# Two projections whose first two units are multiplied by turns inside the residual

**Trace summary.** The page is one execution under the profiler, slowest core; times in us unless marked ns, Lnnn a source line. Parts: engine busy times, 40 slices in busy tenths (PEclk is TensorE's granted clock), DMA queues, the critical chain, the costliest instruction groups (busy, mean ns, idle before and its releaser), DMA issues.

```text
span 2606.4 us, 42702 instructions
## 1 busy us (share of the span) xinstructions
PE 2465.9 (95%) x17695; PEld 2275.5 (87%) x17695; DVE 1748.0 (67%) x2801; ACT 1336.2 (51%) x2372; POOL 236.0 (9%) x247
## 2 busy tenths in 40 slices
PE   3779999899998999999999998999999999999999
PEld 2679899899997788888888887988888989989999
DVE  6867666777887776567666667665655565665664
ACT  2335556555444555455544555555565554644454
POOL 0001120210002000000000003111110020121100
PEclk7889999999999999999999998999999999999999
DMA  9966656569996687678656763433334534444462
GB/s 320 384 232 194 194 187 202 187 202 302 295 297 189 177 243 212 193 222 242 190 184 190 194 188 124 157 114 124 116 118 135 173 113 146 146 130 128 136 190 98
DMA packets 506591, 493.14 MB, mean 189 GB/s; under 512 B 15063, under 2 KB 480366, under 8 KB 506126
## 3 DMA queue, kind: packets, MB, share of 16 engines
q1 hardware_dynamic: 506398, 490.42, 60.3%
HBM read 488.28 MB, written 2.10 MB: 188 GB/s over the span
## 4 chain that ended last, share of the span: by engine, by line
PE 80%; DVE 10%; ACT 5%; DMA 3%; issue 2%; POOL 1%; SPq 0%; DVEq 0%; ACTq 0%
PE bank L474 19%; PE bank L457 15%; PE bank L459 14%; PE bank L458 14%; PE bank L476 10%; DVE acc L1627 2%; DVE wl L1597 2%; DMA araw<-in_w_ada_dram 2%; ACT wh L1043 1%; PE bank L880 1%; PE bank L977 1%; PE bank L854 1%; PE bank L650 1%; PE bank L437 1%; DVE t L1970 1%
## 5 line engine op out<-in xcount | busy, mean ns | idle before, releaser
L1597 DVE TENSOR_TENSOR wl<-wraw,wh 128x512 fp32r<-128x512 f32 x1464 | 1039.5, 716 | 784.9 <-ACT wh L1043 781.1
L1043 ACT ACTIVATE wh<-wraw 128x512 fp32r<-128x512 f32 x1464 | 917.9, 630 | 1150.9 <-PE bank L459 758.3
L457 PE MATMUL bank<-ah,wh 128*128 128x256 f32 (+1 forms) x3488 | 1029.7, 295 | 24.6 <-DVE wl L1597 14.4
L459 PE MATMUL bank<-ah,wl 128*128 128x256 f32 (+1 forms) x3488 | 997.6, 286 | 0.0
L458 PE MATMUL bank<-al,wh 128*128 128x256 f32 (+1 forms) x3488 | 994.9, 285 | 0.0
L457 PEld LDWEIGHTS bank<-ah,wh 128*128 128x128 f32 x3488 | 665.4, 191 | 60.6 <-issue 21.8
L458 PEld LDWEIGHTS bank<-al,wh 128*128 128x128 f32 x3488 | 663.8, 190 | 3.5 <-issue 1.2
L459 PEld LDWEIGHTS bank<-ah,wl 128*128 128x128 f32 x3488 | 664.1, 190 | 0.0
L474 PE MATMUL bank<-pair,wh 128*128 128x512 f32 x1408 | 495.3, 396 | 8.4 <-DVE pair L1702 4.9
L476 PE MATMUL bank<-pair,wl 128*128 128x256 f32 x1408 | 395.8, 281 | 0.0
L474 PEld LDWEIGHTS bank<-pair,wh 128*128 128x128 f32 x1408 | 265.6, 189 | 70.4 <-DVE pair L1702 9.1
(11 more groups left out here) (349 smaller groups left out, 2198.4 us busy)
## 6 DMA issues: line engine op xcount, KB each, us to landing
araw<-in_w_ada_dram SPq DMA_DIRECT2D x192, 512.0 KB, 5.1
wraw<-in_w_ffn_in_dram SPq DMA_DIRECT2D x176, 512.0 KB, 5.3
wraw<-in_w_in_dram SPq DMA_DIRECT2D x74, 1024.0 KB, 6.2
wraw<-in_attn_w_in_dram SPq DMA_DIRECT2D x48, 1024.0 KB, 5.2
wraw<-in_gla_w_in_dram SPq DMA_DIRECT2D x48, 1024.0 KB, 5.4
wraw<-in_w_ffn_out_dram SPq DMA_DIRECT2D x40, 1024.0 KB, 5.4
wraw<-in_w_out_dram SPq DMA_DIRECT2D x16, 1024.0 KB, 7.2
wraw<-in_attn_w_out_dram SPq DMA_DIRECT2D x16, 1024.0 KB, 5.4
```

Of the source, the lines that this page charges most:

```text
L457: pe.e.matmul(out(j), wh, ah(kt), start=first(j, i), stop=False, skip_group_check=True)
L459: m = pe.e.matmul(out(j), wl, ah(kt), start=False, stop=last(j, i), skip_group_check=True)
L1043: act.e.activation(k.wh[:, s % RING, :], src, ACT.Copy).then_inc(k["high_made"], 1)
L1597: dve.e.tensor_tensor(k.wl[:, r, :], src, k.wh[:, r, :].bitcast(F32), ALU.subtract).then_inc(k["low_made"], 1)
```

**Starting point.**

| what | value |
|---|---|
| median of 3 runs | 2603.48 us (2603.37 to 2607.73) |
| profiled execution, own time | 2607.73 us |
| its span | 2606.4 us |
| TensorE busy | 2465.9 us, 95% |
| VectorE busy | 1748.0 us, 67% |
| ScalarE busy | 1336.2 us, 51% |
| attention residual | about 1604 to 1632 us of the span |
| gla residual | about 2116 to 2150 us of the span |

**Task.**

```python
def second_block(x, meta_tokens, ...):
    h = jnp.concatenate([meta, x], axis=1)            # 272 x 2048
    for i in range(DEPTH_2):                          # 0: attention, 1: gla
        y = rmsnorm_2(h, pre_norm[i])
        if i % N_MIXERS == 0:
            y = attention_mixer(y, attn_w_in, ...)    # y @ w_in (2048 x 6144), rope, softmax, @ w_out
        else:
            y = gla_mixer(y, gla_w_in, ...)           # y @ w_in (2048 x 6144 + 32 low-rank columns), scan, @ w_out
        h = h + rmsnorm_2(y, post_norm[i])            # the residual
    return h[:, N_META:]
```

**Patch.** In both projections the first two units are now multiplied inside the residual, two eighths of the one and two of the other by turns. The weights of the two units are loaded in that order, in pieces of four row tiles of each. The splits of eighths 4 to 13 are made inside the residual's loop, where it was those of eighths 4 to 9. The first unit is read out once 14 of the 16 eighths are multiplied, and the rope steps of the first attention unit, the low-rank steps of gla and one key step move to later slots.

```diff
--- before.py
+++ after.py
@@ -79,6 +79,11 @@
     return S if name == "gla_in" and (u < 4 or u >= 16) else T2
 
 
+def turn_at(e, x):
+
+    return 8 * e + x if e else FIRST_TURN[x]
+
+
 def flat(ap):
     return ap.rearrange("p a b -> p (a b)")
 
@@ -96,6 +101,8 @@
 ATTN_IN_ORDER = [8, 0, 12, 1, 9, 2, 13, 3, 10, 4, 14, 5, 11, 6, 15, 7] + list(range(16, 24))
 ROPE2 = [(e, u) for e, u in enumerate(ATTN_IN_ORDER) if u < 12]
 ROPED = {u: 2 * n + 2 for n, (e, u) in enumerate(ROPE2)}
+FIRST_TURN = {9: 14, 11: 16, 15: 20, 16: 21, 17: 22, 19: 22, 20: 23, 21: 23, 23: 25}
+FIRST_SPLITS = {5: 0, 7: 1, 8: 2, 9: 3, 10: 4, 11: 5, 12: 6, 13: 7, 14: 8, 15: 9}
 A2, A2_GAP = 33, 19
 GLA_IN_ORDER = [0, 4, 8, 9, 1, 5, 10, 11, 2, 6, 12, 13, 3, 7, 14, 15] + list(range(16, 24))
 A3, A3_GAP = 48, 28
@@ -343,9 +350,15 @@
             stage(f"ffn_out{part}", [whole(w_fo, c * 256, 16 * part) for c in range(8)])
         stage("hidden2", [hidden(32 + c) for c in range(12)])
         stage("ffn_out2", [third(u) for u in range(6)])
-        stage("attn_in", [whole(t["attn_in"], c * 256) for c in ATTN_IN_ORDER])
+        def braided(w, order):
+
+            fours = lambda i, r: r[:, 1024 * i:1024 * i + 1024].rearrange("p (k n) -> p k n", n=256)
+            pieces = [[((lambda r, i=i: fours(i, r)), columns(w, order[i] * 256, 4 * j, 4)) for i in range(2)] for j in range(4)]
+            return [pieces[0:2], pieces[2:4]] + [whole(w, c * 256) for c in order[2:]]
+
+        stage("attn_in", braided(t["attn_in"], ATTN_IN_ORDER))
         stage("attn_out", [whole(t["attn_out"], c * 256) for c in range(8)])
-        stage("gla_in", [whole(t["gla_in"], c * 256) for c in GLA_IN_ORDER])
+        stage("gla_in", braided(t["gla_in"], GLA_IN_ORDER))
         stage("gla_out", [whole(t["gla_out"], c * 256) for c in range(8)])
         self.n_units, self.n_subs = n_units, 8 * n_units
         self.up_after = self.w_pieces[2 * self.unit["hidden2"]]
@@ -798,10 +811,9 @@
 
     pe, u0 = k.pe, k.unit[name]
     order = ATTN_IN_ORDER if name == "attn_in" else GLA_IN_ORDER
-    for c in range(1, 24):
+    for c in range(2, 24):
         n = tokens_of(name, order[c])
-        if c >= 2:
-            pe.wait_ge(k[f"{name}_evicted"], c - 1)
+        pe.wait_ge(k[f"{name}_evicted"], c - 1)
         pe_unit(k, u0 + c, lambda j: k.b(2 * (c % 2) + j, n), n, stage=stage)
 
 
@@ -884,7 +896,7 @@
 
     steps = []
     for n, (e, u) in enumerate(ROPE2):
-        steps += [(8 * e + 15, turned, (n, 0)), (8 * e + 19, turned, (n, 1))]
+        steps += [(turn_at(e, 15), turned, (n, 0)), (turn_at(e, 19), turned, (n, 1))]
     for g in range(8):
         a = A2 + A2_GAP * g
         steps += [(a, tokens, (g,))] + [(a + x, scores, (g, n)) for n, x in enumerate(SCORES2)]
@@ -895,24 +907,27 @@
         do(*args)
 
 
-def pe_first_unit(k, name, stage, i0, low_rank=False):
-
-
-    pe, s0, n = k.pe, 8 * k.unit[name], tokens_of(name, (ATTN_IN_ORDER if name == "attn_in" else GLA_IN_ORDER)[0])
+def pe_first_units(k, name, stage, i0, low_rank=False):
+
+
+    pe, s0 = k.pe, 8 * k.unit[name]
+    order = ATTN_IN_ORDER if name == "attn_in" else GLA_IN_ORDER
     if low_rank:
         pe.wait_ge(k["low_rank_split"], 1)
-    for q in range(8):
-        for kt in (2 * q, 2 * q + 1):
+    for e in range(16):
+        u, q = e % 4 // 2, 2 * (e // 4) + e % 2
+        n = tokens_of(name, order[u])
+        for kt in (2 * q, 2 * q + 1) if u == 0 else ():
             pe_sum(k, i0 + kt, T2, kt == 0, kt == KT - 1)
         pe.wait_ge(k["operand_made"], 8 * stage + q + 1)
-        if low_rank:
+        if low_rank and u == 0:
             for kt in (2 * q, 2 * q + 1):
                 for i, (w, a) in enumerate(((k.wlr_high, k.ah), (k.wlr_high, k.al), (k.wlr_low, k.ah))):
                     m = pe.e.matmul(k.b(5, p=48), w[:, kt, :], a[:, kt, :], start=kt == 0 and i == 0,
                                     stop=kt == KT - 1 and i == 2, skip_group_check=True)
             if q == 7:
                 m.then_inc(k["low_rank_made"], 1)
-        pe_products(k, s0 + q, lambda j: k.b(j, n), lambda kt: k.ah[:, kt, 0:n], lambda kt: k.al[:, kt, 0:n],
+        pe_products(k, s0 + e, lambda j: k.b(2 * u + j, n), lambda kt: k.ah[:, kt, 0:n], lambda kt: k.al[:, kt, 0:n],
                     (2 * q, 2 * q + 1), lambda j, i: q == 0 and i == 0, lambda j, i: q == 7 and i == 1)
 
 
@@ -921,7 +936,7 @@
     pe, s0 = k.pe, 8 * k.unit["gla_in"]
     for n in range(16):
         d, j = n // 8, n % 8
-        yield s0 + 11 + n // 2
+        yield s0 + 15 + n // 2
         pe.wait_ge(k["low_rank_in"], 64) if not n else None
         pe.wait_ge(k["lr_made"], 1)
         if n >= 4:
@@ -1022,10 +1037,10 @@
     pe_to_y(k, k.unit["w_out"], S, 1, 0)
     pe_residual(k, 16, S)
     pe_feed_forward(k)
-    pe_first_unit(k, "attn_in", 3, 32)
+    pe_first_units(k, "attn_in", 3, 32)
     pe_project(k, "attn_in", 3)
     pe_to_y(k, k.unit["attn_out"], T2, 4, 2, "attn_in_evicted")
-    pe_first_unit(k, "gla_in", 5, 48, True)
+    pe_first_units(k, "gla_in", 5, 48, True)
     pe_project(k, "gla_in", 5)
     pe_to_y(k, k.unit["gla_out"], S, 6, 3, "gla_in_evicted")
     pe_finish(k)
@@ -1302,8 +1317,8 @@
         if gain is not None:
             act.e.activation(k.ah[:, kt, 0:n], k.X[:, kt, 0:n], ACT.Copy,
                              scale=gain[:, kt:kt + 1]).then_inc(k["operand_high"], 1)
-        if u is not None and kt % 2 and kt >= 5:
-            act_split(k, 8 * u + (kt - 5) // 2 + RING)
+        if u is not None and kt in FIRST_SPLITS:
+            act_split(k, 8 * u + FIRST_SPLITS[kt] + RING)
     act.wait_ge(k["squares_summed"], i0 + 16)
     act_root(k, k.rs2, n)
 
@@ -1357,8 +1372,8 @@
 
 def act_attn_in(k):
     act, u0 = k.act, k.unit["attn_in"]
-    for c, u in enumerate(ATTN_IN_ORDER):
-        act_unit(k, u0 + c, first=0 if c else 6)
+    for c, u in list(enumerate(ATTN_IN_ORDER))[1:]:
+        act_unit(k, u0 + c, first=2 if c == 1 else 0)
         if u >= 16:
             act.wait_ge(k["attn_in_evicted"], c + 1)
             x = flat(k.proj2[:, 2 * u:2 * u + 2, :])
@@ -1439,11 +1454,11 @@
 
     steps = []
     for n, (e, u) in enumerate(ROPE2):
-        steps += [(8 * e + 9, squares, (n, 0)), (8 * e + 11, squares, (n, 1))]
-        steps += [(8 * e + 17, sums, (n, 0)), (8 * e + 21, sums, (n, 1))]
+        steps += [(turn_at(e, 9), squares, (n, 0)), (turn_at(e, 11), squares, (n, 1))]
+        steps += [(turn_at(e, 17), sums, (n, 0)), (turn_at(e, 21), sums, (n, 1))]
         if u >= 8:
             p = u - 8
-            steps += [(A2 + A2_GAP * (2 * p - 1) + 10 if p else 22, key_root, (p,))]
+            steps += [(A2 + A2_GAP * (2 * p - 1) + 10 if p else 25, key_root, (p,))]
     for g in range(8):
         a = A2 + A2_GAP * g
         steps += [(a - 1, query_root, (g,)), (a + 1, tokens, (g,))] + [(a + x + 2, exps, (g, n)) for n, x in enumerate(SCORES2)]
@@ -1471,8 +1486,8 @@
 
 
 def act_gla_in(k):
-    for c in range(24):
-        act_unit(k, k.unit["gla_in"] + c, first=0 if c else 6)
+    for c in range(1, 24):
+        act_unit(k, k.unit["gla_in"] + c, first=2 if c == 1 else 0)
 
 
 def gates_of(k, h):
@@ -1960,8 +1975,8 @@
                                        in1=k.ah[:, kt, 0:m_n].bitcast(F32), op0=ALU.mult, op1=ALU.subtract)
         if kt % 2:
             m.then_inc(k["operand_made"], 1)
-            if u is not None and kt >= 5:
-                dve_split(k, 8 * u + (kt - 5) // 2 + RING)
+        if u is not None and kt in FIRST_SPLITS:
+            dve_split(k, 8 * u + FIRST_SPLITS[kt] + RING)
 
     x0 = k.x_base
     for kt in range(KT):
@@ -2037,10 +2052,10 @@
     dve_scale(k, k.gate1, 80, 64, 4, 0.0)
 
 
-def dve_scaled(k, name, c, u, to):
+def dve_scaled(k, name, c, u, to, end=8):
 
     dve, b, n = k.dve, 2 * (c % 2), tokens_of(name, to)
-    dve.wait_ge(k["eighth_multiplied"], 8 * (u + 1))
+    dve.wait_ge(k["eighth_multiplied"], 8 * u + end)
     for j in range(2):
         m = dve.e.tensor_tensor(k.proj2[:, 2 * to + j, 0:n], k.b(b + j, n), k.rs2[:, 0:n], ALU.mult)
     m.then_inc(k[f"{name}_evicted"], 1)
@@ -2048,8 +2063,9 @@
 
 def dve_attn_in(k):
     u0 = k.unit["attn_in"]
-    for c, u in enumerate(ATTN_IN_ORDER):
-        dve_unit(k, u0 + c, first=0 if c else 6)
+    first = lambda q: dve_scaled(k, "attn_in", 0, u0, ATTN_IN_ORDER[0], 14) if q == 5 else None
+    for c, u in list(enumerate(ATTN_IN_ORDER))[1:]:
+        dve_unit(k, u0 + c, first if c == 1 else None, 2 if c == 1 else 0)
         dve_scaled(k, "attn_in", c, u0 + c, u)
     dve_gated(k, 7)
 
@@ -2126,11 +2142,11 @@
 
     steps = []
     for n, (e, u) in enumerate(ROPE2):
-        steps += [(8 * e + 17, sined, (2 * n,)), (8 * e + 19, turned, (n, 0)), (8 * e + 21, sined, (2 * n + 1,)),
-                  (8 * e + 23, turned, (n, 1))]
+        steps += [(turn_at(e, 17), sined, (2 * n,)), (turn_at(e, 19), turned, (n, 0)),
+                  (turn_at(e, 21), sined, (2 * n + 1,)), (turn_at(e, 23), turned, (n, 1))]
         if u >= 8:
```

(13 more changed lines are left out.)

**Outcome.** New time over old: 1.0026, so close to no change.

| kernel | median | runs |
|---|---|---|
| before | 2604.37 us (2600.01 to 2611.55) | 20 |
| changed | 2609.75 us (2604.99 to 2617.63) | 20 |

The ratio is 1.0026, with a 95% interval of 1.0020 to 1.0032: slower by 6.8 us (5.2 to 8.3); the medians of the two rows lie 5.4 us apart. The profiled execution of the changed kernel took 2611.55 us, its span is 2610.3 us.

A forecast was written before the change was run, and what follows sets the result against it. The prediction took TensorE to bound the kernel where the change acts. Gaps filled (-1.2), waits in attention (+1.8) and gla (+1.0) and rope turns (+1.0) gave +2.6 us on 2603.5: 2606.0 us, range 2602.0 to 2610.5.

The forecast's parts named there:

- the crowded rope steps: First attention unit's rope turns: two fall on slot 23, the second waits for VectorE's work on the first; about +1 us.
- only gaps of the attention residual can be won: Attention residual: eighths of the second unit fill TensorE's gaps, at most some 1.2 us; in gla nothing.
- the split of the fifteenth eighth now stands behind root and reciprocal: Attention, ahead of eighth 14: its split needs 3.3 us after the last sums, eighth 13 covers 1.48; TensorE waits 1.8 us.
- The same in gla: Gla, same wait: six low-rank matmuls of 0.75 us stand between as well, so TensorE waits 1.0 us.
- the first slow microseconds stay as they are: Residuals: the first slow microseconds stay; no term for them in the sum.
- The sum: Whole kernel: -1.2 + 1.8 + 1.0 + 1.0 = +2.6 us, on 2603.5.
- The chances: Whole kernel: faster by over 0.2% 0.05, within 0.2% 0.80, slower by over 0.2% 0.15.
- The strongest other way: TensorE behind its splits hides the reciprocal's wait, turns cost nothing, only 1.2 us come back: about 2602 us; no own chance.

The follow-up runs named there:

- both edits: Changed kernel with the first attention unit's rope steps spread and the last four sums of squares ahead of eighth 11 in both residuals: 2605.63 us, ratio 0.9993.

**Why the waits were foreseen and the price of the rope steps was not.**

The main cause of the slowdown is waits of TensorE that the change added in places other than where it filled gaps: 1.85 us ahead of the fifteenth eighth of attention, about 3.3 us at the rope steps of the first attention unit, 1.15 us ahead of the fifteenth eighth of gla. With the rope steps spread and the last sums of squares moved early, the kernel took 2605.63 us, 0.9993 of the kernel before (0.9982 to 1.0004), where the change as made took 1.0026 of it (1.0020 to 1.0032).

- **The step that failed: the crowded rope steps were priced at about 1 us, for one wait, and cost 3.3 us.** A slot is the place of one eighth in the order. The prediction had two of the steps fall on slot 23 and the second wait for VectorE's work on the first. The table of slots puts the three turns of TensorE on slots 20, 22 and 23, and ScalarE's copies of the head sums, which free the bank, on slots 22 and 23. Two turns wait, and first of all for ScalarE, which the prediction did not name. Each was 1.1 us of idle and cost some 0.6 us more: a second wait inside the turn, for VectorE, and the part that an idle counted from a modelled end leaves out. Spreading the steps alone shortened the way from the attention residual's first reciprocal to the scores from 84.09 to 80.77 us, and the kernel took 1.0011 of the kernel before (1.0001 to 1.0022).
- **That only gaps of the attention residual can be won, 1.2 us.** Borne out as an upper bound. With the rope steps spread and the last sums early, attention reached its scores 1.27 us sooner than before (78.85 for 80.12 us), of which some 0.3 us may be an earlier rise of the clock. The gla residual had no gaps.
- **That the split of the fifteenth eighth now stands behind root and reciprocal, 1.8 us in attention.** Right. TensorE idled 1.68 us there, 1.85 us from start to start. Moving the last four sums ahead of the twelfth eighth took the idle away and shortened the way to the scores by 1.8 us.
- **The same in gla, 1.0 us.** Right: 0.99 us of idle, 1.15 us start to start, again 0.99 us of idle in the kernel with only gla by turns.
- **That the first slow microseconds stay as they are.** This put the clock at nothing. In the changed kernel's trace it rose 12.9 us behind the gla reciprocal, in the trace before 10.7 us behind it, which is the 1.1 us that the trace lost in gla beyond the wait. In the kernel with only gla by turns it rose after 10.4 us, so the loss isn't there each time.
- **The sum.** Forecast +2.6 us. With 1.85, 3.3 and 1.15 for the three waits and the gaps' 1.2 taken off, it is +5.1 us, just below the timed 5.2 to 8.3; with the clock's 1.1 it comes near the 6.3 us between the two traces. What the clock adds in the timed runs, on the mean, was not measured.
- **The chances.** The ratio of 1.0026 falls under slower by over 0.2%, which had 0.15, with the interval beginning at 0.20%; 0.80 stood on within 0.2%. The time itself, 2609.75 us, was inside the range of 2602.0 to 2610.5, for whose upper end the prediction gives no reason. The rope term at 3.3 us alone would have put the forecast at +4.9 us.
- **The strongest other way**, that TensorE runs behind its splits and that this hides the reciprocal, had its condition fulfilled and still did not come about. ScalarE had idled 5.55 us and VectorE 5.35 us when the last sums came, so splits and squares were ready long before. But the sums stand in TensorE's own order right ahead of the fourteenth eighth, so TensorE's delay puts off the root as much as the products, and only that one eighth is left to cover root, reciprocal and split. Moving the sums, and not a faster split, took the wait away.

**What to carry to other kernels.**

When units are braided to fill gaps, look where the step lands that needs the whole reduction: every split that now stands behind root and reciprocal must be covered by products still to do, here some 3.5 us of them (the changed kernel took 3.56 us from the first product behind the last sums to the first one that needs the late split, and one eighth covers 1.5), and sums can be moved forward to get them. A table that moves steps of several engines must keep the consumer on a later slot than the producer. Here ScalarE's step on a slot comes behind a split that waits until that slot's eighth is multiplied, so a turn of TensorE on the same slot waited, 1.1 us both times.

**What the runs showed of the hardware that was not expected.**

A stretch of half clock can stand behind a short idle, in some executions and not in others; the traces show where it stands and not what set it off. Ahead of one and the same product of the scores TensorE idled 1.93 us in all six kernels. With both edits, the clock was down behind it:

```profile
1891.70:1895.07 3.37, 3.37 (x14) 3.22 (x15) 0.77 (x2) 0.99 (x3) 0.00 (x0) 0.56 0.73 254
```

With only the rope steps spread, at the same place it was not:

```profile
1894.60:1900.00 5.40, 5.37 (x39) 5.21 (x40) 2.57 (x7) 2.84 (x7) 0.00 (x0) 1.00 0.45 158
```

It cost 1.6 us (from the end of this idle to that of the next it is 23.8 us, in the four traces without the drop 22.3). It came in two of the six traces, the two of kernels with the sums early. The kernel with only gla by turns had such a drop behind 1.55 us of idle in the scan:

```profile
2270.00:2273.00 3.00, 3.00 (x15) 2.86 (x14) 0.69 (x1) 2.36 (x5) 0.00 (x0) 0.61 0.41 144
```

0.56 and 0.61 are means of the two levels, 1.2 and 2.4 GHz. The Trainium skill, "TensorE: Matmul & The Clock Gate", Part 1, says that the throttle's window runs freely of the kernel, so that the number of slow matmuls differs from run to run. The traces agree: 12, 12 and 9 products at the low clock in three executions of the same gla residual (the changed kernel, the one with the rope steps spread and the one with only gla by turns). Whether moving the sums shifts the phase so that the drop comes more often was not tested. The lesson for reading is that one profile can hold one to three microseconds of the clock's doing, so a loss of this size is assigned only after marks inside the span show where it lies, here 1.1 us in gla, 1.6 us at the scores and 1.5 us in the scan.
